# A hybrid S5/SGU block on one core: the first norm's sums as columns, spread by ones times diagonals

## Chip, cores and metric

One core of a Trainium2 chip runs the whole program. The metric is device time in microseconds (us), the median of several runs. PE is TensorE, DVE is VectorE, ACT is ScalarE, POOL is GpSimd, SP is SyncE.

## What is computed

A block on x (256 tokens, 1024 features) with a context ctx of the same size. The part that matters here is the first step, a modulated RMS norm of both, and the product with the first 512 columns of w_in:

```python
def rms_norm(x, g):
    x32 = x.astype(jnp.float32)
    y = x32 * lax.rsqrt(jnp.mean(x32 * x32, axis=-1, keepdims=True) + EPS)
    return y.astype(x.dtype) * g

mod = silu(c) @ w_ada + b_ada            # sh1, sc1, ga1, sh2, sc2, ga2
h  = rms_norm(x,  g_mix) * (1 + sc1)  + sh1
hc = rms_norm(ctx, g_mix) * (1 + sc1c) + sh1c
u, u_ctx = h @ w_in[:, :512], hc @ w_in[:, :512]
dt = exp(log_step); mag = exp(a_re * dt)   # S5 discretisation:
ab = mag * (cos(a_im * dt), sin(a_im * dt))
```

Behind it come an S5 recurrence over u and u_ctx, a spatial gating branch, the merge of the branches, a second norm and a convolutional feed-forward net, whose result is normed once more.

## The kernel before

Everything is float32, features on the partitions: x, ctx and h are 8 feature tiles of 128 partitions by 256 tokens. In `h_all` each tile k holds 512 columns, ctx in the first 256, x in the rest. The order of each engine is written out by hand; semaphores tie the engines together. `settle()` makes DVE wait for its own marked instructions.

The start, up to the product u:

- SP issues the transfers in the order they are wanted: x, ctx, then units of 1 MB: `early` (the modulation weights of tile k), the two units of u's weights (`U_INU`), and so on. ACT's queue loads `a_raw` and the small parameters.
- DVE (L936 to L958) works out the argument of the S5 sine as soon as `a_raw` and the first exponential are there: eight dependent instructions of 32 columns. ACT takes the exponentials and the sines (L707 to L726).
- The squares of x go to ACT (even tiles, L714) and DVE (odd tiles, L932), into the place where h will be. PE sums them over the partitions with ones as the weights (L350): 8 matmuls of 256 columns, each result on all partitions at once. Then ACT takes the root (L730), and the same is done for ctx (L714, L932, L350, L734). DVE takes the two reciprocals, 256 columns each (L1061).
- PE then makes the modulation rows of tiles 0 and 1 (L362, `first_rows`; one job is 8 matmuls with 32-column weights, four side by side), ACT copies them (L739), and PE turns them into columns (L381, `first_pick`).
- For each tile k DVE multiplies ctx and x by the reciprocals (L1065), waits for the pick, makes mod1 and scale1 (L1067, L1070), and does one piece of the S5 preparation (`discretise` at tile 0, `state_powers` at tile 1, `input_matrix` at tile 2, then products and sums of the source matrices). ACT applies scale and shift to both halves (L748) and copies the rows of tile k+2. PE adds tile k to the four banks of u (L392, 4 matmuls of 512 columns), with the rows of tile k+2 in the middle and the pick of tile k+1 ahead.
- POOL clears `b_pad` (L313) when the second job of modulation rows is done: `pool.wait_ge(s_ada_ps, 2)`.

The code around the sums on PE:

```python
for of, dst, at in ((s_sqx, bank[6], TOK), (s_sqc, bank[7], 0)):
    for k in range(KD):
        pe.wait_ge(of[k % 2], k // 2 + 1)
        mx = pe.matmul(dst[:, 0:TOK], ones[:, :], h_all[:, k, at:at + TOK], start=(k == 0), stop=(k == KD - 1))
    mx.then_inc(s_sq_used, 1)
```

A float32 matmul stands in the trace as two records, each with a weight load (PEld) of its own.

Of the kernel before, what the change touches and what calls it, by code (L numbers as in the profile page):

```python
# [19 lines left out]
ALU = mybir.AluOpType  # L20
ACT = mybir.ActivationFunctionType

P = 128
D = 1024
# [37 lines left out]
PAIRS_D = KF // 2  # L62
PRODUCT_BANK = {1: 4, 2: 5, 3: 6, 5: 7, 7: 3, 6: 0, 4: 1, 8: 2}
# [14 lines left out]
def build(nc, x_t, ctx_t, pk, s5raw, early_w, ring_w, up_w, ln, sgu_w, sgu_b, mod_w, c_row, g_row, out):  # L78
    with ExitStack() as ctx:
# [79 lines left out]
        rstd = sb("rstd", 512)  # L159
        power8 = rstd[:, :].rearrange("p (r e c) -> p r e c", r=2, e=BLK)  # L160
# [15 lines left out]
        bn = sb("bn", 2 * 6 + 2 * 2 + 4 + 1)  # L176
        token_sum, token_bias, token_std = bn[:, 0:5], bn[:, 5:8], bn[:, 8:10]
# [24 lines left out]
        s_sqx, s_sqc = [[sem(f"{name}_squares_by_{e}") for e in ("act", "dve")] for name in ("x", "ctx")]  # L202
# [53 lines left out]
        def _(sp):  # L256
# [48 lines left out]
        def _(pool):  # L305
# [5 lines left out]
                               pattern=[[-1, P]], channel_multiplier=1).then_inc(s_const, 1)  # L311
            pool.wait_ge(s_ada_ps, 2)
# [31 lines left out]
        def _(pe):  # L344

            pe.wait_ge(s_const, 1)
            for of, dst, at in ((s_sqx, bank[6], TOK), (s_sqc, bank[7], 0)):
                for k in range(KD):
                    pe.wait_ge(of[k % 2], k // 2 + 1)
                    mx = pe.matmul(dst[:, 0:TOK], ones[:, :], h_all[:, k, at:at + TOK], start=(k == 0), stop=(k == KD - 1))  # L350
                mx.then_inc(s_sq_used, 1)
# [14 lines left out]
            def first_rows(k):  # L366
                if k < 6:
                    pe.wait_ge(s_early[k], 16)
                else:
                    ring_ready(pe, U_ADA1 + k - 6)  # L370
                if k in (2, 3):
                    pe.wait_ge(s_std, k - 1)
                elif k >= 4:
                    pe.wait_ge(s_mod1, k - 3)
                modulation_rows(bank[4 + k % 4][:, 0:2 * P], early[k], s_ada_ps)

            def first_pick(k):

                pe.wait_ge(s_rows, k + 1)
                for a in range(2):  # L380
                    mx = pe.matmul(bank[4 + k % 4][:, 2 * P + 2 * a:2 * P + 2 * a + 2], rows1[:, k % 2, a * P:(a + 1) * P], par("pick"),  # L381
                                   start=True, stop=True)
                mx.then_inc(s_pick, 1)

            def u_of_tile(k):
                pe.wait_ge(s_h, 2 * (k + 1))
                for m in range(KS):
                    if m == KS // 2 and k + 2 < KD:
                        first_rows(k + 2)
                    if k == 0 and m % 2 == 0:  # L390
                        ring_ready(pe, U_INU + m // 2)
                    mx = pe.matmul(bank[m][:, :], ring[:, U_INU + m // 2, ((m % 2) * KD + k) * P:((m % 2) * KD + k + 1) * P],  # L392
# [253 lines left out]
            pe.wait_ge(s_std, 3)  # L646
# [49 lines left out]
        def _(act):  # L696
# [10 lines left out]
            act.activation(small[:, 0:DP], a_raw[:, 2 * DP:3 * DP], ACT.Exp).then_inc(s_trig, 1)  # L707
            act.wait_ge(s_trig_in, 1)
            act.activation(small[:, 2 * DP:3 * DP], small[:, DP:2 * DP], ACT.Exp).then_inc(s_trig, 1)

            def half_of_squares(src, at, done):

                for k in range(0, KD, 2):
                    act.activation(h_all[:, k, at:at + TOK], src[:, k, :], ACT.Square).then_inc(done, 1)  # L714

            act.wait_ge(s_x, 16)
            half_of_squares(x_sb, TOK, s_sqx[0])


# [4 lines left out]
            act.wait_ge(s_trig_in, 2)  # L724
            act.activation(small[:, 5 * DP:6 * DP], small[:, 4 * DP:5 * DP], ACT.Sin).then_inc(s_trig, 1)
            act.activation(small[:, 6 * DP:7 * DP], small[:, 4 * DP:5 * DP], ACT.Sin, scale=0.5).then_inc(s_trig, 1)  # L726
# [781 lines left out]
```

## Time and profile before

| | |
|---|---|
| median of 3 runs | 490.46 us (490.07 to 492.64) |
| the profiled execution, its own time | 488.6 us |
| its span, first to last instruction | 486.4 us |
| PE busy | 459.5 us, 94% of the span |
| DVE busy | 389.7 us, 80% |
| ACT busy | 104.0 us, 21% |
| POOL busy | 43.3 us, 9% |
| mean granted PE clock | 0.985 |

A busy share is an average over the whole program. The chain of work that ended last says which engine's work sets the end in each stretch, and the timeline says how much room the others had there. The prediction compares with the profiled execution's own time, 2.2 us above its span.

### The profile page before, as it was taken

Reading aid. Unit: us, or ns where it says so; the run is one execution under the profiler, and the core shown is the slowest. Engines: PE = TensorE matmul, PEld = TensorE weight load, DVE = VectorE, ACT = ScalarE, POOL = GpSimd, SP = SyncE. Lnnn points to the kernel's source line nnn. Section 1 sums busy time; section 2 is a strip of 40 time slices with the busy share of each in tenths; the row PEclk is TensorE's granted clock in tenths of the full one; section 3 lists DMA queues with packets and bytes.
Section 4 is the critical chain, followed back from the end, with each engine's and each line's share of the span. In section 5 each row is a group of like instructions: output and inputs, shape, how many; then the busy total and the mean of one; then the engine's idle time right before and its main releaser. Section 6 shows DMA issues by size and latency. Waiting matters only on the chain.

```text
span 486.4 us, 7769 instructions
## 1 busy us (share of the span) xinstructions
PE 459.5 (94%) x2660; PEld 351.1 (72%) x2660; DVE 389.7 (80%) x815; ACT 104.0 (21%) x195; POOL 43.3 (9%) x74
## 2 busy tenths in 40 slices
PE   3799999999999899989999999999999999879994
PEld 2444456899888788878878888888888885334463
DVE  3699999999999867951057999999999997199735
ACT  5322345043122143001062101110111012100002
POOL 0100020004030322000000011110110111000000
PEclk9999999999999999999999999999999999979998
DMA  8991499545999999844998344434433442000002
GB/s 335 424 389 40 175 331 170 195 154 97 109 307 413 394 369 408 329 170 147 411 422 327 123 169 174 146 121 166 172 120 140 171 172 86 0 0 1 0 0 86
DMA packets 21786, 96.87 MB, mean 199 GB/s; under 512 B 6464, under 2 KB 7104, under 8 KB 12928
## 3 DMA queue, kind: packets, MB, share of 16 engines
q1 hardware_dynamic: 14880, 74.70, 42.7%
q0 software_dynamic: 5488, 20.19, 13.1%
q10 hardware_dynamic: 1392, 1.63, 0.9%
q8 instruction: 18, 0.29, 0.2%
q14 instruction: 8, 0.07, 0.1%
HBM read 93.91 MB, written 2.59 MB: 198 GB/s over the span
## 4 chain that ended last, share of the span: by engine, by line
PE 90%; DVE 5%; issue 1%; ACT 1%; DMA 1%; DVEq 0%; ACTq 0%
PE bank L658 30%; PE bank L669 12%; PE bank L466 12%; PE bank L392 6%; PE bank L623 6%; PE bank L574 6%; PE bank L441 3%; PE bank L426 3%; PE bank L350 2%; PE bank L362 2%; PE bank L455 2%; PE bank L555 1%; PE bank L414 1%; PE bank L592 1%; DMA a_raw<-s5raw 1%
## 5 line engine op out<-in xcount | busy, mean ns | idle before, releaser
L658 PE MATMUL bank<-h_all,s_region 128*128 128x256 f32 x704 | 152.4, 379 | 0.7 <-ACT ctx_region L867 0.7
L658 PEld LDWEIGHTS bank<-h_all,s_region 128*128 128x128 f32 x704 | 133.6, 190 | 19.2 <-ACT ctx_region L867 1.1
L1332 DVE SCALAR_TENSOR_TENSOR ctx_region<-ctx_region,pk_sb 128x189 f32<-128x189 f32 (+2 forms) x352 | 127.5, 434 | 0.2 <-DVE ctx_region L1332 0.2
L466 PE MATMUL bank<-h_all,ring_region 128*128 128x256 f32 x256 | 57.9, 388 | 0.0
L466 PEld LDWEIGHTS bank<-h_all,ring_region 128*128 128x128 f32 x256 | 49.5, 194 | 7.6 <-issue 0.6
L669 PE MATMUL bank<-s_region,ring_region 128*128 128x512 f32 (+1 forms) x132 | 47.6, 521 | 0.0
L669 PEld LDWEIGHTS bank<-s_region,ring_region 128*128 128x128 f32 x132 | 25.1, 190 | 22.2 <-issue 21.0
L867 ACT ACTIVATE ctx_region<-bank 128x512 f32<-128x512 f32 x22 | 13.1, 597 | 124.6 <-PE bank L658 68.2
L916 DVE TENSOR_TENSOR s_region<-s_region,power 128x2048 f32<-128x2048 f32 (+1 forms) x16 | 38.0, 2419 | 0.1
L1247 DVE SCALAR_TENSOR_TENSOR s_region<-s_region 128x1024 f32<-128x1024 f32 x28 | 33.3, 1221 | 1.7 <-DMA s_region<-mod_w 1.2
L392 PE MATMUL bank<-h_all,ring_region 128*128 128x512 f32 x64 | 30.8, 611 | 2.0 <-ACT h_all L748 2.0
L1322 DVE TENSOR_SCALAR ctx_region<-ctx_region,pk_sb 128x256 f32<-128x256 f32 x44 | 21.1, 521 | 12.0 <-ACT ctx_region L867 10.8
L339 POOL TENSOR_TENSOR ring_region<-gates,ctx_region 128x256 f32 x22 | 16.3, 740 | 159.9 <-ACT gates L872 159.9
L623 PE MATMUL bank<-h_all,ring_region 128*128 128x256 f32 x128 | 28.2, 380 | 1.4 <-DVE h_all L1277 1.4
L574 PE MATMUL bank<-z_region,ring_region 128*128 128x256 f32 x128 | 28.0, 379 | 0.0
L623 PEld LDWEIGHTS bank<-h_all,ring_region 128*128 128x128 f32 x128 | 24.2, 190 | 5.0 <-issue 1.8
L574 PEld LDWEIGHTS bank<-z_region,ring_region 128*128 128x128 f32 x128 | 24.2, 190 | 3.3
L1290 DVE SCALAR_TENSOR_TENSOR x_region<-bank,mod,x_region 128x256 f32<-128x256 f32 x8 | 3.5, 480 | 25.5 <-PE bank L623 25.5
L392 PEld LDWEIGHTS bank<-h_all,ring_region 128*128 128x128 f32 x64 | 11.1, 190 | 13.6 <-issue 11.6
L332 POOL DMA_DIRECT2D s_region<-mod_w x28 | 14.7, 530 | 39.2 <-DVE s_region L1247 39.1
L350 PE MATMUL bank<-h_all,ones 128*128 128x256 f32 x32 | 9.4, 450 | 8.2 <-ACT h_all L714 8.1
L669 PE MATMUL bank<-s_region,z_region 128*128 128x512 f32 x22 | 12.3, 724 | 5.1 <-DVE z_region L1345 5.1
(204 smaller groups left out, 474.8 us busy)
## 6 DMA issues: line engine op xcount, KB each, us to landing
s_region<-up_w SPq DMA_DIRECT2D x33, 1024.0 KB, 4.8
ring_region<-ring_w SPq DMA_DIRECT2D x27, 1024.0 KB, 8.2
s_region<-mod_w POOLq DMA_DIRECT2D x28, 512.0 KB, 8.2
s_region<-early_w SPq DMA_DIRECT2D x4, 1024.0 KB, 21.5
gates<-early_w SPq DMA_DIRECT2D x2, 1024.0 KB, 12.2
s_region<-k_scratch POOLq DMA_DIRECT2D x8, 256.0 KB, 12.4
x_region<-x_t SPq DMA_DIRECT2D x1, 1024.0 KB, 5.1
ctx_region<-ctx_t SPq DMA_DIRECT2D x1, 1024.0 KB, 7.4
```

The source lines that it names most:

```text
L339: pool.tensor_tensor(ffn_act[:, bass.ds(i * 2 + b, 1), :].rearrange("p a t -> p (a t)"), silu_sb[:, b, :], conv[:, b, TOK:2 * TOK], ALU.mu ...
L350: mx = pe.matmul(dst[:, 0:TOK], ones[:, :], h_all[:, k, at:at + TOK], start=(k == 0), stop=(k == KD - 1))
L392: mx = pe.matmul(bank[m][:, :], ring[:, U_INU + m // 2, ((m % 2) * KD + k) * P:((m % 2) * KD + k + 1) * P], h_all[:, k, :], start=(k == 0) ...
L466: mx = pe.matmul(bank[5 - j % 2][:, mm * TOK:(mm + 1) * TOK], ring[:, u % RING, (mm * KD + k) * P:(mm * KD + k + 1) * P], h_x[:, k, :], st ...
L574: mx = pe.matmul(bank[PROJ_BANK[m % 4]][:, (1 - half) * TOK:(2 - half) * TOK], ring[:, u % RING, t * P:(t + 1) * P], src[:, k, :], start=( ...
L623: mx = pe.matmul(bank[OUT_BANK[i]][:, mm * TOK:(mm + 1) * TOK], ring[:, u % RING, (mm * KD + k) * P:(mm * KD + k + 1) * P], merged[:, k, : ...
L658: mx = pe.matmul(bank[s % 3][:, half * TOK:(half + 1) * TOK], up_ring[:, s, (half * KD + k) * P:(half * KD + k + 1) * P], h2[:, k, :], sta ...
L669: mx = pe.matmul(bank[PRODUCT_BANK[n]][:, cols], lhs(i), rhs(i)[:, cols], start=(i == 0), stop=(i == PAIRS_D - 1))
L916: mark(dve.tensor_tensor(o, a, b, op))
L1247: dve.scalar_tensor_tensor(out=mod_tile[t % MTS], in0=mod_tile[t % MTS], scalar=1.0, in1=c_bc, op0=ALU.mult, op1=ALU.mult, accum_out=mod_s ...
L1322: dve.tensor_scalar(dst[half], src[half], cw[:, tile[half], 4], par("conv_b")[:, tile[half]], ALU.mult, ALU.add).then_inc(s_conv, 1)
L1332: dve.scalar_tensor_tensor(out=o, in0=a, scalar=cw[:, tile[half], (dy + 1) * 3 + dx + 1], in1=o, op0=ALU.mult, op1=ALU.add).then_inc(s_con ...
```

## The change

It does the following:

- The squares of ctx no longer wait for the root of x. ACT squares x's even tiles, DVE x's odd tiles and then six tiles of ctx, POOL tiles 3 and 7 of ctx.
- PE takes the squares as the weights and one column of ones as the moving operand: for each tile and each half of 128 tokens one matmul of one column, 32 in all. The sums stand as 4 columns of bank 6, with tokens on the partitions.
- One root and one reciprocal on 128x4; DVE multiplies the identity by each of the 4 columns (4 diagonals, 128x512 in all), and one matmul with ones as weights spreads them over all partitions into bank 7. The norm products read that bank.
- The argument of the sine moves from ahead of the squares to behind tile 0's scale, `discretise` from tile 0 to tile 1, in front of `state_powers`. ACT's sines follow tile 0's h.
- The modulation rows use three banks instead of four, as bank 7 is taken.
- A unit of u's weights holds four feature tiles for all outputs instead of two outputs for all feature tiles, so tiles 0 to 3 need only the first one. The second one is issued four transfers later.

Of the diff, with what is cut marked by dots (the waits on `s_std` and `s_sq_used` further down count one less):

```diff
+POOL_SQUARES = (3, 7)
+ROW_BANKS = (4, 5, 6)
...
+        rcol = bn[:, 0:4]
...
             sp.dma_start(early[0], early_w[0]).then_inc(s_early[0], 16)
-            for u in (U_INU, U_INU + 1):
-                sp.dma_start(ring[:, u, :], ring_w[u]).then_inc(s_ring[u], 16)
-            sp.dma_start(early[1], early_w[1]).then_inc(s_early[1], 16)
+            sp.dma_start(ring[:, U_INU, :], ring_w[U_INU]).then_inc(s_ring[U_INU], 16)
+            for k in range(1, 3):
+                sp.dma_start(early[k], early_w[k]).then_inc(s_early[k], 16)
             sp.dma_start(m_region[:, 2304:2304 + 1024], s5raw[:, 3 * DP:3 * DP + 1024]).then_inc(s_braw, 16)
-            for k in range(2, 6):
+            sp.dma_start(early[3], early_w[3]).then_inc(s_early[3], 16)
+            sp.dma_start(ring[:, U_INU + 1, :], ring_w[U_INU + 1]).then_inc(s_ring[U_INU + 1], 16)
+            for k in range(4, 6):
                 sp.dma_start(early[k], early_w[k]).then_inc(s_early[k], 16)
...
+            pool.wait_ge(s_ctx, 16)
+            for k in POOL_SQUARES:
+                pool.tensor_tensor(h_all[:, k, 0:TOK], ctx_sb[:, k, :], ctx_sb[:, k, :], ALU.mult).then_inc(s_sqc[1], 1)
             pool.wait_ge(s_ada_ps, 2)
             pool.memset(b_pad, 0.0).then_inc(s_pad, 1)
...
-            for of, dst, at in ((s_sqx, bank[6], TOK), (s_sqc, bank[7], 0)):
-                for k in range(KD):
-                    pe.wait_ge(of[k % 2], k // 2 + 1)
-                    mx = pe.matmul(dst[:, 0:TOK], ones[:, :], h_all[:, k, at:at + TOK], start=(k == 0), stop=(k == KD - 1))
-                mx.then_inc(s_sq_used, 1)
+            def column_sums(k, at, c0):
+                for h in range(2):
+                    mx = pe.matmul(bank[6][:, c0 + h:c0 + h + 1], h_all[:, k, at + h * P:at + (h + 1) * P], ones[:, 0:1],
+                                   start=(c0 == 2 and h + k == 0), stop=(k == KD - 1), skip_group_check=True)
+                return mx
+
+            for k in range(KD):
+                pe.wait_ge(s_sqx[k % 2], k // 2 + 1)
+                column_sums(k, TOK, 2)
+            for k in range(KD):
+                if k in POOL_SQUARES:
+                    pe.wait_ge(s_sqc[1], POOL_SQUARES.index(k) + 1)
+                else:
+                    pe.wait_ge(s_sqc[0], k + 1 - sum(p < k for p in POOL_SQUARES))
+                mx = column_sums(k, 0, 0)
+            mx.then_inc(s_sq_used, 1)
+            pe.wait_ge(s_rdiag, 1)
+            pe.matmul(bank[7][:, :], ones[:, :], rstd_diag, start=True, stop=True).then_inc(s_rbc, 1)
...
-                if k in (2, 3):
-                    pe.wait_ge(s_std, k - 1)
-                elif k >= 4:
-                    pe.wait_ge(s_mod1, k - 3)
-                modulation_rows(bank[4 + k % 4][:, 0:2 * P], early[k], s_ada_ps)
+                if k == 2:
+                    pe.wait_ge(s_std, 1)
+                elif k >= 3:
+                    pe.wait_ge(s_mod1, k - 2)
+                modulation_rows(bank[ROW_BANKS[k % 3]][:, 0:2 * P], early[k], s_ada_ps)
...
             act.wait_ge(s_sq_used, 1)
-            act.activation(rstd[:, TOK:2 * TOK], bank[6][:, 0:TOK], ACT.Sqrt, scale=1.0 / D, bias=EPS).then_inc(s_std, 1)
...
+            act.activation(rcol, bank[6][:, 0:4], ACT.Sqrt, scale=1.0 / D, bias=EPS).then_inc(s_std, 1)
...
+                if k == 0:
+                    act.wait_ge(s_trig_in, 2)
+                    act.activation(small[:, 5 * DP:6 * DP], small[:, 4 * DP:5 * DP], ACT.Sin).then_inc(s_trig, 1)
+                    act.activation(small[:, 6 * DP:7 * DP], small[:, 4 * DP:5 * DP], ACT.Sin, scale=0.5).then_inc(s_trig, 1)
...
+            dve.wait_ge(s_std, 1)
+            mark(dve.reciprocal(rcol, rcol))
+            settle()
+            dve.wait_ge(s_const, 2)
+            for j in range(4):
+                ins = dve.tensor_scalar(rstd_diag[:, j * P:(j + 1) * P], ident[:, :], rcol[:, j:j + 1], None, ALU.mult)
...
+            dve.wait_ge(s_rbc, 1)
             for k in range(KD):
                 for src, off in ((ctx_sb, 0), (x_sb, TOK)):
-                    dve.tensor_tensor(h_all[:, k, off:off + TOK], src[:, k, :], rstd[:, off:off + TOK], ALU.mult).then_inc(s_norm, 1)
+                    dve.tensor_tensor(h_all[:, k, off:off + TOK], src[:, k, :], bank[7][:, off:off + TOK], ALU.mult).then_inc(s_norm, 1)
...
                 if k == 0:
+                    trig_args()
+                elif k == 1:
                     discretise()
-                elif k == 1:
                     state_powers()
```

How the instructions stand, engine by engine. On PE, at the very start before (L350 is the sums, L362 rows, L381 picks, L392 u):

```order
L350 MATMUL bank<-h_all,ones 128x256 x16
L362 MATMUL bank<-gates,c_pad 32x256 x16
L381 MATMUL bank<-pk_sb,merge_tmp 128x2 x4
L392 MATMUL bank<-h_all,ring_region 128x512 x2
L362 MATMUL bank<-s_region,c_pad 32x256 x8
```

and in the changed kernel (L361 sums, L376 the spreading matmul, L387 rows, L406 picks, L417 u):

```order
L361 MATMUL bank<-ones,h_all 128x1 x32
L376 MATMUL bank<-rstd,ones 128x512
L387 MATMUL bank<-gates,c_pad 32x256 x16
L406 MATMUL bank<-pk_sb,merge_tmp 128x2 x4
L417 MATMUL bank<-h_all,ring_region 128x512 x2
L387 MATMUL bank<-s_region,c_pad 32x256 x8
```

The first two jobs of rows now stand behind the spreading matmul, not right behind the sums. On DVE, from the start to tile 0's scale and what follows it, before (L932 squares, L1065 norm, L1067 mod1, L1070 scale1):

```order
L916 TENSOR_TENSOR small<-a_raw,small 128x32
L919 TENSOR_SCALAR small<-small 128x32 x2
L954 SCALAR_TENSOR_TENSOR small<-small 128x32 x4
L958 TENSOR_SCALAR small<-small 128x32
L932 TENSOR_TENSOR h_all<-x_region 128x256 x4
L932 TENSOR_TENSOR h_all<-ctx_region 128x256 x4
L1061 RECIPROCAL rstd<-rstd 128x256 x2
L1065 TENSOR_TENSOR h_all<-ctx_region,rstd 128x256
L1065 TENSOR_TENSOR h_all<-x_region,rstd 128x256
L1067 TENSOR_TENSOR mod<-bank,pk_sb 128x4
L1070 TENSOR_SCALAR scale<-mod,pk_sb 128x2
L916 TENSOR_TENSOR small<-small 128x32
```

and in the changed kernel (L950 and L954 squares, L1080 diagonals, L1089 norm, L1091 mod1, L1094 scale1):

```order
L950 TENSOR_TENSOR h_all<-x_region 128x256 x4
L954 TENSOR_TENSOR h_all<-ctx_region 128x256 x6
L1076 RECIPROCAL bn<-bn 128x4
L1080 TENSOR_SCALAR rstd<-ident,bn 128x128 x4
L1089 TENSOR_TENSOR h_all<-ctx_region,bank 128x256
L1089 TENSOR_TENSOR h_all<-x_region,bank 128x256
L1091 TENSOR_TENSOR mod<-bank,pk_sb 128x4
L1094 TENSOR_SCALAR scale<-mod,pk_sb 128x2
L931 TENSOR_TENSOR small<-a_raw,small 128x32
L934 TENSOR_SCALAR small<-small 128x32 x2
L975 SCALAR_TENSOR_TENSOR small<-small 128x32 x4
L979 TENSOR_SCALAR small<-small 128x32
```

The eight instructions of the sine's argument have moved from ahead of all squares to between tile 0's scale and tile 1's norm.

## Rows read from the trace of the kernel before

**Rows 1.** The page: the chain that ended last, by engine.

```profile
PE 90%; DVE 5%; issue 1%; ACT 1%; DMA 1%; DVEq 0%; ACTq 0%
```

**Rows 2.** That chain in order of time: start us, us, what.

```profile
8.63 4.51 PE bank L350 x14
...
13.90 3.73 PE bank L350 x16
...
18.08 1.76 DVE rstd L1061
...
22.73 1.98 PE bank L392 x4
```

**Rows 3.** Weight loads: timeline of PEld in three windows, then line L350's durations.

```profile
7.28 0.29 PEld L350 LDWEIGHTS bank<-h_all,ones 128*128 128x128 f32 x1 [7.28 <-issue]
...
7.28 0.50 PEld L350 LDWEIGHTS bank<-h_all,ones 128*128 128x128 f32 x2 [7.28 <-issue]
...
19.56 0.52 PEld L381 LDWEIGHTS bank<-pk_sb,merge_tmp 128*128 128x128 f32 x4 [0.41 <-issue]
...
L350 PEld LDWEIGHTS bank<-h_all,ones x32: 186/190/338, 7.3 to 17.0; 128*128 128x128 f32 x32
```

**Rows 4.** Windows: PE, PEld, DVE, ACT, POOL busy (x), PE clock, DMA share, GB/s.

```profile
8.60:11.00 2.40, 2.37 (x6) 1.92 (x7) 2.33 (x7) 2.37 (x5) 0.00 (x0) 1.00 1.01 427
...
19.50:22.70 3.20, 1.24 (x12) 1.04 (x8) 3.00 (x15) 1.47 (x3) 1.80 (x1) 1.00 1.01 422
165.20:168.00 2.80, 0.66 (x14) 0.47 (x14) 1.58 (x5) 0.00 (x0) 0.60 (x2) 1.00 1.00 404
168.20:171.40 3.20, 3.20 (x9) 2.45 (x9) 3.11 (x5) 0.90 (x2) 1.30 (x3) 0.50 1.04 421
...
429.20:434.30 5.10, 5.10 (x6) 2.12 (x7) 5.10 (x2) 0.00 (x0) 0.00 (x0) 0.50 0.00 0
```

**Rows 5.** Timeline of all engines, the start: start us, us, instruction [idle before].

```profile
6.06 0.23 ACT L707 ACTIVATE small<-a_raw 128x32 f32<-128x32 f32 x1 [3.03 <-DMA a_raw<-s5raw]
...
7.16 0.87 DVE L954 SCALAR_TENSOR_TENSOR small<-small 128x32 f32<-128x32 f32 x4
...
9.50 1.43 DVE L932 TENSOR_TENSOR h_all<-ctx_region 128x256 f32<-128x256 f32 x4
...
17.55 2.08 PE L362 MATMUL bank<-gates,c_pad 128*32 128x256 f32 x32
...
18.56 0.59 PEld L362 LDWEIGHTS bank<-gates,c_pad 128*32 128x32 f32 x16 [0.42 <-DMA gates<-early_w]
...
19.73 1.80 POOL L313 MEMSET gates<- 128x2048 f32 x1 [17.85 <-PE bank L362]
...
20.73 0.82 DVE L1070 TENSOR_SCALAR scale<-mod,pk_sb 128x2 f32<-128x2 f32 x1
```

**Rows 6.** Nearest rows for a product on POOL and a wide scale on DVE.

```profile
L339 POOL TENSOR_TENSOR ring_region<-gates,ctx_region 128x256 f32 x22 | 16.3, 740 | 159.9 <-ACT gates L872 159.9
...
74.25 0.28 DVE L919 TENSOR_SCALAR small<-rstd 128x256 f32<-128x256 f32 x1
```

**Rows 7.** Timeline of the stage of u: DVE, ACT and PEld at tiles 2, 4, 7.

```profile
29.25 0.42 DVE L1065 TENSOR_TENSOR h_all<-ctx_region,rstd 128x256 f32<-128x256 f32 x1
...
30.12 0.23 DVE L1070 TENSOR_SCALAR scale<-mod,pk_sb 128x2 f32<-128x2 f32 x1
...
31.14 1.08 ACT L748 ACTIVATE h_all<-h_all,mod,scale 128x256 f32<-128x256 f32 x2
...
32.88 0.30 PEld L392 LDWEIGHTS bank<-h_all,ring_region 128*128 128x128 f32 x2
...
40.75 0.23 DVE L1070 TENSOR_SCALAR scale<-mod,pk_sb 128x2 f32<-128x2 f32 x1
...
43.04 0.30 PEld L392 LDWEIGHTS bank<-h_all,ring_region 128*128 128x128 f32 x2
...
53.40 0.16 DVE L1067 TENSOR_TENSOR mod<-bank,pk_sb 128x4 f32<-128x4 f32 x1 [0.59 <-PE bank L381]
```

More of the change, by code:

```diff
@@ L201, in build @@
         s_sq, s_sq_used = sem("squares_ready"), sem("squares_used")
-        s_sqx, s_sqc = [[sem(f"{name}_squares_by_{e}") for e in ("act", "dve")] for name in ("x", "ctx")]
+        s_sqx = [sem(f"x_squares_by_{e}") for e in ("act", "dve")]
+        s_sqc = [sem(f"ctx_squares_by_{e}") for e in ("dve", "pool")]
+        s_rdiag, s_rbc = sem("reciprocal_diagonals_ready"), sem("reciprocals_spread")
         s_std = sem("std_ready")
@@ L380, in first_pick @@
                 for a in range(2):
[L381 removed]
+                    mx = pe.matmul(bank[ROW_BANKS[k % 3]][:, 2 * P + 2 * a:2 * P + 2 * a + 2], rows1[:, k % 2, a * P:(a + 1) * P], par("pick"),
                                    start=True, stop=True)
@@ L926, in _ @@
             t0, t1, t2, t3, k_re, k_im, den, turns = (col(i) for i in range(7, 15))
-            def half_of_squares(src, at, done):
-                for k in range(1, KD, 2):
-                    dve.tensor_tensor(h_all[:, k, at:at + TOK], src[:, k, :], src[:, k, :], ALU.mult).then_inc(done, 1)
             dve.wait_ge(s_raw, 16)
@@ L936, in _ @@
             dve.tensor_tensor(re_dt, are, dt, ALU.mult).then_inc(s_trig_in, 1)
-            tt(phase, aim, dt, ALU.mult)
-            settle()
-            ts(turns, phase, 1.0 / TWO_PI, None, ALU.mult)
-            settle()
-            ts(t0, turns, ROUND_MAGIC, ROUND_MAGIC, ALU.add, ALU.subtract)
-            rest, parts = TWO_PI, []
-            for _ in range(3):
-                e = np.floor(np.log2(rest))
-                part = np.floor(rest / 2.0 ** (e - 7)) * 2.0 ** (e - 7)
-                parts.append(float(part))
-                rest -= part
@@ L949, in _ @@
-            parts.append(float(rest))
-            cur = phase
-            for i, part in enumerate(parts):
-                settle()
-                nxt = (t1, t2, t1, t2)[i]
-                mark(dve.scalar_tensor_tensor(out=nxt, in0=t0, scalar=-part, in1=cur, op0=ALU.mult, op1=ALU.add))
-                cur = nxt
-            settle()
-            dve.tensor_scalar(red, cur, float(np.float32(3.1415925)), float(np.float32(-3.1415925)), ALU.min, ALU.max).then_inc(s_trig_in, 1)
-            dve.wait_ge(s_x, 16)
@@ L961, in _ @@
-            half_of_squares(x_sb, TOK, s_sqx[1])
-            dve.wait_ge(s_ctx, 16)
-            half_of_squares(ctx_sb, 0, s_sqc[1])
+            dve.wait_ge(s_x, 16)
+            for k in range(1, KD, 2):
+                dve.tensor_tensor(h_all[:, k, TOK:2 * TOK], x_sb[:, k, :], x_sb[:, k, :], ALU.mult).then_inc(s_sqx[1], 1)
+            dve.wait_ge(s_ctx, 16)
+            for k in range(KD):
+                if k not in POOL_SQUARES:
+                    dve.tensor_tensor(h_all[:, k, 0:TOK], ctx_sb[:, k, :], ctx_sb[:, k, :], ALU.mult).then_inc(s_sqc[0], 1)
@@ new lines, in trig_args @@
+            def trig_args():
+                tt(phase, aim, dt, ALU.mult)
+                settle()
+                ts(turns, phase, 1.0 / TWO_PI, None, ALU.mult)
+                settle()
+                ts(t0, turns, ROUND_MAGIC, ROUND_MAGIC, ALU.add, ALU.subtract)
+                rest, parts = TWO_PI, []
+                for _ in range(3):
+                    e = np.floor(np.log2(rest))
+                    part = np.floor(rest / 2.0 ** (e - 7)) * 2.0 ** (e - 7)
+                    parts.append(float(part))
+                    rest -= part
+                parts.append(float(rest))
+                cur = phase
+                for i, part in enumerate(parts):
+                    settle()
+                    nxt = (t1, t2, t1, t2)[i]
+                    mark(dve.scalar_tensor_tensor(out=nxt, in0=t0, scalar=-part, in1=cur, op0=ALU.mult, op1=ALU.add))
+                    cur = nxt
+                settle()
+                dve.tensor_scalar(red, cur, float(np.float32(3.1415925)), float(np.float32(-3.1415925)), ALU.min, ALU.max).then_inc(s_trig_in, 1)
```

50 lines of the change are left out of this document (22 added, 28 removed).

## The prediction

> **What bounds the kernel now.** I read the chain of work that ended last first: TensorE (PE) holds 90% of it [rows 1]. So only time before PE's first unbroken stretch, or a new gap in it, can move the end. Then the same chain in order of time for the start [rows 2]: two blocks of norm sums end at 17.6, ScalarE's root and VectorE's (DVE's) reciprocal of 256 columns (1.76) follow, and at 22.73 the first matmul of u starts. From there the chain stays on PE. Call 22.73 U. The timeline of all engines [rows 5] shows what else stands ahead of U: the two jobs of modulation rows, 2.08 us, end at 19.63 (R), GpSimd's (POOL's) clearing of b_pad starts on the second and runs 1.80 us, and the tiny scale instruction of tile 0 takes 0.82 us and ends at 21.56, 0.03 behind the clearing. The step from R to U is thus 3.1 us, and it hangs on the clearing.
>
> **Price of the sums.** Removed: 16 matmuls of 256 columns with ones as weights, 32 records on PE, 3.73 us for the 16 records of ctx, 4.51 us for the last 14 of x, in which the speed changes [rows 2]. Added: 32 matmuls of one column whose weights are 128x128 of squares, 64 records. The nearest rows are the picks (L381), two columns behind a 128x128 weight load: four loads in 0.52 us, (0.52-0.19)/3 = 0.11 from start to start, with 0.19 the usual length of such a load by itself [rows 3]. Early in the program the first load takes 0.29 and two take 0.50, so one more costs 0.21: half speed [rows 3]. The clock column says 1.00 there as everywhere at the start [rows 4], so I take the level from the durations: lower level (1.2 GHz) at 7.3, upper level (2.4 GHz) at 19.6. So the sums cost 64 x 0.11 = 7.1 us at the upper and 64 x 0.213 = 13.6 us at the lower level. PE does them end to end, because it is the slower side: ScalarE and DVE start squares right behind their first instruction of 6.06 to 6.6 [rows 5], as the trigonometric chain (eight steps of 0.22, [rows 5]: 4 in 0.87) has moved away; first square ready at 6.6, PE starts at 6.7. DVE's six squares of ctx (0.36 each, ctx was there by 9.50, [rows 5]) end by 11.7, POOL's two (0.74 each, [rows 6]) by 11.0; PE is then still in x at the lower level.
>
> **The clock decides T, the end of the sums.** Before, PE left the lower level at about 11: 16 records of 256 columns in 3.73 us are 0.22 each at the upper level, twice that at the lower, and the 14 of x in 4.51 us [rows 2] are 6 slow and 8 fast ones; 6 also start in 8.6 to 11.0 [rows 4]. If the clock rises at 11.1 again: (11.1-6.7)/0.213 = 21 loads, 43 more at 0.11 = 4.8, plus 0.3 for the last matmul: T = 16.2. A rise at 9 gives 15.2, at 13.5 gives 17.4, none gives 6.7+13.6+0.2 = 20.5. (Then the rise came 2.5 us after PE's work at 8.63, at 429.2 PE worked over 5 us without one [rows 4]; from 6.7 on that makes 9 to 13.)
>
> **From T to U.** Before, R was T+2.0, since the rows stood right behind the sums, and the reciprocal ran beside them [rows 2, 5]. Now PE waits for root (0.25), reciprocal of 4 columns (0.2), four 128x128 products with the identity (0.22 for 32 columns to 0.28 for 256 alone [rows 5, 6], overlapped about 0.15 each, 0.6) and hops: 1.1 us. The spread of 512 columns holds PE 0.9 (two such matmuls take 1.98, [rows 2]), then two row jobs, 2.1. R = T+4.1. The second early unit, which PE took up only at 18.56 [rows 5], is one transfer earlier and no limit for a second job at T+3. The clearing still starts at R (the edit leaves its wait on the second row job), the scale of tile 0 again falls into it, so U = R+3.1 = T+7.2. Before it was T+5.1. Squares of ctx that no longer wait for the root of x, and the two reciprocals of 1.75 us, are saved; 2.1 us of serial tail come back for them. With T = 16.2, U = 23.4: **+0.7 us**.
>
> **The moved chain.** The trigonometric arguments (8 x 0.22 = 1.74 us) now stand on DVE between tile 0's scale and tile 1's norm, and everything on DVE behind is 1.74 later against U; moving the discretisation one place down changes only what is between tile 0 and 2. Slack: tile 2's scale ends at 30.35, ScalarE needs 0.03+1.08 for both halves, so h could be there at 31.46; PE wants it at 32.88 [rows 7]. 31.46+1.74 = 33.20: PE waits 0.3. Tile 4: scale ends 40.98, h 42.09+1.74 = 43.83 against 43.04+0.3: another 0.5. Tiles 3 and 5 to 7 have more room; at tile 7 DVE waited 0.59 for its pick [rows 7], so it ends some 0.4 later against PE than before, which I count as nothing, with 0.5 as upper bound. **+0.8 us.** Reading the reciprocals from PSUM: 0, bound +-0.05 for each of 16 products. ScalarE's sines with their table load lie between tile 0's h and the rows of tile 2, 3 us that it waits anyway: 0. Three row banks instead of four: the rows of tile k+2 want only mod1 of tile k-1, ready a tile earlier: 0. Weights of u by feature tile: same matmuls, the second unit is wanted four tiles, 20 us, later and stands only four transfers of 2.5 us further back: 0. Of the rest of SP's queue, the input matrix's raw values (half a transfer) move one unit back and are wanted at tile 2, over 10 us after they land: 0. POOL's clearing stands behind its two squares, over by 11, and starts at about 20: 0. On ScalarE the second exponential comes behind the squares of x and is read only at tile 1: 0.
>
> Sum: +0.7+0.8 = +1.5 us on the profiled execution, 488.6 us of its own time (span 486.4). That is 1.9 under the median of the three runs, 490.46; I add the 1.5 to the median: **492.0 us**, +0.3%. A measurement here tells about 0.5% (2.45 us) from no change.
>
> **Rivals.** *A, the forecast:* clock rises during the sums as before. For it: while PE had nothing but picks of 0.11 per load and gaps (19.5 to 22.7, 1.24 us busy) the column stayed at 1.00, and the first two matmuls of u ran at the upper level (1.98 us, [rows 2]); it fell only after a stretch with 0.66 of 2.8 us busy [rows 4]. Rises at 9 to 13.5 and the bounds give U = 22.4 to 24.6, 490.9 to 493.6. Chance 0.53.
>
> *B, slower:* loads with one column each don't bring the upper level. No row shows a rise under such work; both rises that the column shows came under matmuls of 256 and 512 columns, with 0.50 for all of 168.2 to 171.4 and of 429.2 to 434.3 [rows 4]. Then T = 20.5, spread from 21.6 at half speed (the 3.0 us to R become 5.6, drains aside); if half speed lasts 4 us of them, between those two stretches, R = 21.6+4+0.9 = 26.5, U = 29.6, +6.9, and +0.8: 498.2; to 500 if u's first tiles are slow too. It decides as soon as the rise comes after 15. Chance 0.35.
>
> *C, the loads hide:* a one-column matmul costs next to nothing and the load of the next weights passes under it, as loads do under 256 columns in the old sums (16 records in 3.73 us, none of it for loads [rows 2]). The picks' 0.11 us [rows 3] speak against it. Then the squares set T: 11.7+0.3 = 12.0, R = 16.1 (4.1 behind T; the second unit, 1 MB at 427 GB/s = 2.5 us before 18.56, is there at 16.1, so at least 17.1), U = 20.2, -2.5+0.8 = -1.7: 488.8, and 488.0 if the clearing misses the scale. Chance 0.12. [...]
>
> **Numbers.** Predicted 492.0, own range of A 490.9 to 493.6. The 8-in-10 range must take in A and B and the edge of C: 488.8 to 500.0. Faster by over 0.5% (under 488.0): 0.08 of C and 0.02 of A. Slower (over 492.9): 0.35 of B, 0.11 of A. Within: 0.40 of A, 0.04 of C. That gives 0.10, 0.44, 0.46.
>
> **What would show it.** The column sums: 64 loads, 0.21 apart and then 0.11 (A), 0.21 to the end at 20.5 (B), under 0.1 (C). U at 23.4, T+7.2. The clearing of b_pad over tile 0's scale. PE waits on h of tiles 2 and 4, 0.3 and 0.5. Wrong would be a U under 22, a scale of tile 0 that runs free, or no wait at tile 2.

## The result, and the profile after

The changed kernel takes **499.34 us** at the median of four runs (494.98 to 499.48), against 490.26 for the kernel before: ratio 1.0175, 95% interval 1.0126 to 1.0224. It is slower, by 1.3 to 2.2%. The predicted point was 492.0. 499.34 lies inside the range of 488.8 to 500.0, but only because that range was drawn to take in rival B; it is 5.7 us above the upper end of the forecast's own range (493.6). The profiled run took 499.33 us; its span is 497.4 where it was 486.4, so 11.0 us are to be found.

First the page of the kernel after: span, the clock row, and the chain that ended last by engine [rows 1].

```profile
span 497.4 us, 7820 instructions
...
PEclk9979999999999979999999999999999999979998
...
PE 91%; DVE 5%; issue 1%; ACT 1%; DMA 1%; DVEq 0%; ACTq 0%
```

PE still holds the chain. What is new is a dip of the clock in the third slice (25 to 37 us). The chain in order of time (start us, us, what), from the first square to tile 1 of u, answers to [rows 2]:

```profile
6.67 13.80 PE bank L361 x64
...
20.91 0.89 DVE rstd L1080 x4
...
21.84 2.07 PE bank L376 x2
23.91 2.61 PE bank L387 x32
26.52 0.55 PE bank L406 x4
...
27.29 1.17 DVE scale L1094
...
28.48 1.10 ACT h_all L759 x2
...
29.63 3.78 PE bank L417 x4
33.41 1.87 PE bank L387 x16
```

The 64 one-column records fill 13.80 us without a break. The first four records of u (two matmuls) take 3.78 us where they took 1.98 [rows 2], and the next row job 1.87 where a later one takes 1.00: half speed. The windows (busy us and count of PE, PEld, DVE, ACT, POOL, then granted clock, DMA share, GB/s) show the same from 28.9 on, as [rows 4] did for later stretches:

```profile
7.00:20.00 13.00, 13.00 (x63) 13.00 (x62) 3.80 (x9) 3.56 (x7) 1.60 (x2) 1.00 1.02 424
...
28.90:35.50 6.60, 5.87 (x21) 2.06 (x22) 5.74 (x37) 2.47 (x6) 0.00 (x0) 0.50 0.99 409
35.70:40.00 4.30, 4.30 (x24) 1.94 (x27) 4.02 (x16) 1.00 (x3) 0.00 (x0) 1.00 0.04 16
```

The first line says 1.00 although 62 loads start in 13.0 us, 0.21 each. As in the prediction, the column is no witness before its first fall; the durations are. The timeline (start us, us, instruction) shows what stood beside the sums and beside tile 0's scale, as [rows 5, 6]:

```profile
6.64 13.73 PEld L361 LDWEIGHTS bank<-ones,h_all 128*128 128x128 f32 x64 [6.64 <-issue]
...
8.47 2.93 DVE L954 TENSOR_TENSOR h_all<-ctx_region 128x256 f32<-128x256 f32 x6 [0.60 <-DMA ctx_region<-ctx_t]
...
8.52 1.60 POOL L322 TENSOR_TENSOR h_all<-ctx_region 128x256 f32<-128x256 f32 x2 [6.64 <-DMA ctx_region<-ctx_t]
...
26.62 1.80 POOL L324 MEMSET gates<- 128x2048 f32 x1 [16.51 <-PE bank L387]
...
27.29 1.16 DVE L1094 TENSOR_SCALAR scale<-mod,pk_sb 128x2 f32<-128x2 f32 x1
```

The squares end at 11.4 and never hold PE. The scale of tile 0 ends at 28.45, 0.03 behind the clearing.

**Where the 11.0 us are**, all read off the chains: T, the end of the sums, went from 17.6 to 20.47 (+2.85). From T to U, the first matmul of u, it takes 9.16 instead of 5.1 (+4.05), so U went from 22.73 to 29.63. Tile 1 of u follows tile 0 after 7.96 instead of 5.10 (+2.86). The last matmul of u starts at 69.50 instead of 59.74, with the step between tiles unchanged (5.08) behind tile 1. What follows it takes 427.92 instead of 426.64 (+1.28): a stretch at clock 0.50, which began at 168.1 and lasted 3.4 us before [rows 4], now begins at 175.6 and lasts 6.8.

The last two terms, 2.86 and 1.28, are low stretches whose length changes from kernel to kernel (the list at the end), so they are less surely the work of this change than the 6.90 us of U. The shortest of the four runs, 494.98 us, points the same way: its mean granted clock is 0.985 where the other three have 0.975. As an estimate from these means, it spent some 10 us less at half speed; its trace wasn't kept, so where stays open.

### The profile page after: what moved, and what is told of

Read it like the earlier page. It is cut to its first block, busy times and chain, and to the rows that moved or that the text cites. A ratio compares the mean times of both kernels' runs of the same rounds, so it can differ in the third digit from the quotient of the medians.

```text
span 497.4 us, 7820 instructions
## 1 busy us (share of the span) xinstructions
PE 470.3 (95%) x2694; PEld 360.6 (73%) x2694; DVE 389.1 (78%) x820; ACT 103.5 (21%) x191; POOL 45.8 (9%) x76
## 4 chain that ended last, share of the span: by engine, by line
PE 91%; DVE 5%; issue 1%; ACT 1%; DMA 1%; DVEq 0%; ACTq 0%
PE bank L683 29%; PE bank L694 12%; PE bank L491 12%; PE bank L417 6%; PE bank L648 6%; PE bank L599 6%; PE bank L466 3%; PE bank L361 3%; PE bank L451 3%; PE bank L387 2%; PE bank L580 2%; PE bank L480 2%; PE bank L439 1%; PE bank L617 1%; DMA a_raw<-s5raw 1%
## 5 line engine op out<-in xcount | busy, mean ns | idle before, releaser
L417 PE MATMUL bank<-h_all,ring_region 128*128 128x512 f32 x64 | 32.8, 645 | 2.0 <-ACT h_all L759 2.0
L350 POOL TENSOR_TENSOR ring_region<-gates,ctx_region 128x256 f32 x22 | 17.2, 780 | 159.0 <-ACT gates L887 159.0
L417 PEld LDWEIGHTS bank<-h_all,ring_region 128*128 128x128 f32 x64 | 11.8, 202 | 14.6 <-issue 12.5
L361 PE MATMUL bank<-ones,h_all 128*128 128x1 f32 x64 | 13.8, 352 | 6.7 <-ACT h_all L735 6.7
L361 PEld LDWEIGHTS bank<-ones,h_all 128*128 128x128 f32 x64 | 13.7, 332 | 6.6 <-issue 6.6
```

Of the source, the lines that this page charges most:

```text
L350: pool.tensor_tensor(ffn_act[:, bass.ds(i * 2 + b, 1), :].rearrange("p a t -> p (a t)"), silu_sb[:, b, :], conv[:, b, TOK:2 * TOK], ALU.mu ...
L361: mx = pe.matmul(bank[6][:, c0 + h:c0 + h + 1], h_all[:, k, at + h * P:at + (h + 1) * P], ones[:, 0:1], start=(c0 == 2 and h + k == 0), st ...
L417: mx = pe.matmul(bank[m][:, :], ring[:, U_INU + k // 4, ((k % 4) * KS + m) * P:((k % 4) * KS + m + 1) * P], h_all[:, k, :], start=(k == 0) ...
```

## The experiments

Times of an experiment are the median of its runs against the kernel before on the same chip, whose medians were 489.59, 490.68 and 490.32 in the three batches. Two theories stood against each other at first. **W**: it is the width of the moving operand; one column per load doesn't bring the upper level of the clock. **S**: it is the serial form, that is, the number of loads and the tail of diagonals and spread.

### Wider moving operand, same loads

```diff
-  mx = pe.matmul(bank[6][:, c0 + h:c0 + h + 1], h_all[...], ones[:, 0:1], ...)
+  mx = pe.matmul(bank[6][:, (c0 + h) * 128:(c0 + h + 1) * 128], h_all[...], ones[:, 0:128], ...)
-  act.activation(rcol, bank[6][:, 0:4], ACT.Sqrt, ...)
+  act.activation(rcol, bank[6][:, 0:512:128], ACT.Sqrt, ...)
```

> The changed kernel with 128 equal columns of ones as the moving operand instead of one, so the same 64 weight loads, and each sum stands in 128 equal columns of which the root reads one. Theory W (one-column matmuls do not bring PE to its upper level, wider ones do): the loads go from 0.21 to 0.11 apart at about 11, the sums end at 16.2 instead of 20.5, u starts at about 23.4 instead of 29.6, and the run takes 492, 6 to 8 us less than the changed kernel. Rival L (weight loads themselves hold PE at the lower level, whatever streams): the sums end at 20.5 again and the time is that of the changed kernel, 499.

Measured: 490.81 against 489.59, ratio 1.0018 (0.9986 to 1.0049). The chain of this kernel:

```profile
6.59 9.43 PE bank L361 x64
...
17.38 1.12 PE bank L376 x2
18.51 1.86 PE bank L387 x32
...
21.14 1.16 DVE scale L1094
...
23.47 2.81 PE bank L417 x4
```

Its windows, same columns as above:

```profile
7.00:10.50 3.50, 3.50 (x18) 3.50 (x18) 2.91 (x7) 3.44 (x7) 1.60 (x2) 1.00 1.00 416
...
11.00:16.00 5.00, 5.00 (x45) 4.81 (x44) 0.30 (x1) 0.00 (x0) 0.00 (x0) 1.00 1.00 423
```

The loads are the same 64; only the columns behind each are 128 times as many, and PE does *more* work in 4.4 us less. At first 0.19 each, then 0.11: the level rises between 10.5 and 11. Spread and rows then run at the upper level too (1.12 instead of 2.07, 1.86 instead of 2.61). W holds; had the weight loads themselves kept the lower level (rival L), the sums would have ended at 20.5 again. U at 23.47 is what the prediction gave for a rise (23.4).

### Sums in row form, all else of the change kept

```diff
-  column_sums(k, TOK, 2)
+  mx = pe.matmul(bank[7][:, TOK:2 * TOK], ones[:, :], h_all[:, k, TOK:2 * TOK], ...)
...
-  pe.matmul(bank[7][:, :], ones[:, :], rstd_diag, ...).then_inc(s_rbc, 1)
...
-  mark(dve.reciprocal(rcol, rcol))
+  mark(dve.reciprocal(rstd[:, TOK:2 * TOK], rstd[:, TOK:2 * TOK]))
+  dve.wait_ge(s_std, 1)
+  mark(dve.reciprocal(rstd[:, 0:TOK], rstd[:, 0:TOK]))
```

> The changed kernel with the sums and their spread undone (ones as the weights, 256 columns, two roots and two reciprocals of 256 columns), all else kept: squares on three engines, sine's argument late, units' order. Theory W (the loss is in how the sums run on PE and in the tail behind them): sums end at 15.7, the rows of tiles 0 and 1 at 17.8, u starts at 20.9, PE waits 0.3 and 0.5 on tiles 2 and 4: 489.5. Rival (the loss comes from the moved sine or the order of the transfers): 497 to 499 stay.

Measured: 487.51 against 489.59, ratio 0.9963 (0.9941 to 0.9986): faster than both kernels. Chain:

```profile
6.55 5.44 PE bank L361 x16
11.99 3.47 PE bank L368 x16
15.48 0.39 ACT rstd L740
...
15.89 1.76 DVE rstd L1072
...
20.41 3.63 PE bank L409 x4
```

The three-engine squares bring the sums in two blocks back to back, T = 15.46 instead of 17.6, and the reciprocal of x runs under the sums of ctx. U is 20.41. Here T to U takes 4.95, with the clearing in it (tile 0's scale takes 0.68 us beside it). So the squares and the order of transfers are good for something, and the column form is what costs. The rival, a loss that stays at 497 to 499 because of the moved sine or the transfers, is refuted. The waits expected at tiles 2 and 4 don't show: tile 1 starts 6.74 behind tile 0, the others 5.08 apart.

### One-column sums with the level raised ahead of them

Thirteen matmuls of 128 columns, ones by ones, whose result nobody reads, are put ahead of the sums of the changed kernel.

```diff
   pe.wait_ge(s_const, 1)
+  for _ in range(13):
+      pe.matmul(bank[7][:, 0:P], ones[:, :], ones[:, :], start=True, stop=True)
```

> The changed kernel with 13 matmuls of ones with ones, 128 columns, ahead of the sums, their result unused, while PE waits for the first squares. If one-column matmuls can hold the upper level once it is there: loads 0.11 apart all through, sums end at 13.8, u starts at 21.0, 490. If they cannot (theory W): the level falls some us into the sums, which end between 16 and 19.5, u starts at 24 to 28, 493 to 498.

Measured: 494.72 against 489.59, ratio 1.0125 (1.0075 to 1.0175). Windows:

```profile
7.00:10.00 3.00, 3.00 (x30) 3.00 (x29) 2.35 (x6) 2.95 (x6) 1.51 (x2) 1.00 1.02 425
...
10.20:17.00 6.80, 6.80 (x34) 6.80 (x33) 1.17 (x4) 0.34 (x2) 0.00 (x0) 0.50 1.01 425
```

and of its chain:

```profile
6.89 10.39 PE bank L363 x64
...
27.22 3.65 PE bank L419 x4
```

From 7.0 to 10.0 the loads are 0.10 apart: the upper level was there, and one column doesn't slow the load. At 10.1 the clock falls, with PE and PEld busy without a gap by the trace, and 34 records take 6.8 us. One-column matmuls didn't hold the level here either. The low stretch lasts 13.7 us: through the rest of the sums, which end at T = 17.28, through the spread and most of the rows, to 23.8. U is 27.22, T + 9.94.

### The moved sine by itself

The kernel before, with only the argument of the sine and the two sines moved to where the change has them, and the discretisation one tile down.

```diff
-  (the eight steps of the sine's argument ahead of the squares)
...
   if k == 0:
-      discretise()
+      trig_args()
   elif k == 1:
-      state_powers()
+      discretise()
+      state_powers()
```

> The kernel before with only the sine's argument moved behind tile 0's scale and the discretisation to tile 1. Theory of the prediction: u starts as before (22.7, held by the second early unit), PE waits 0.3 on h of tile 2 and 0.5 on that of tile 4, 491.1, +0.8. Rival (ScalarE's sines and the discretisation are hidden in full): no wait, 490.3; second rival (DVE stays late to the end of the stage): over 1.5 us more.

Measured: 490.01 against 489.59, ratio 1.0019 (0.9997 to 1.004). The forecast of +0.8 us can't be told from no change by this median, and the trace doesn't bear on it either. The clock fell at 21.7 for 6.8 us, so tile 1 started 7.95 behind tile 0, and no wait on h is seen at tiles 2 and 4: the slow tile gave DVE more time than the sine took. The last matmul of u starts at 62.43 instead of 59.74, yet what follows is 2.3 us shorter (424.35), as there is no low stretch near 168 us at all. A test of a wait has to hold the clock still.

### Holding the clock, and moving the clearing

The row form, with six unread matmuls of 128 columns in the gap ahead of u, and the clearing of b_pad held to the sixth row job.

```diff
-  pool.wait_ge(s_ada_ps, 2)
+  pool.wait_ge(s_ada_ps, 6)
...
+  for _ in range(6):
+      pe.matmul(bank[7][:, 0:P], ones[:, :], ones[:, :], start=True, stop=True)
```

> The changed kernel with the old row form of the sums, the clearing of b_pad moved from the second to the sixth job of modulation rows, and six matmuls of ones with ones (128 columns, result unused) between the picks and the first matmul of u. Theory: the scale of tile 0 takes 0.2 instead of 0.7 us, u starts at 19.9 instead of 20.4, its first tile runs at the upper level (four records in 1.98 us instead of 3.63), and only now the moved sine shows: PE waits 0.3 on h of tile 2 and 0.5 on h of tile 4. In all about 1.5 us under the row form alone: 486. Rival: the fill does not keep the level, the first tile stays slow, no waits, 0.5 us gained.

Measured: 487.53 against 490.68, ratio 0.9918 (0.9885 to 0.9952). Span 485.6 to the 485.4 of the row form alone, so in its own terms nothing was gained (the expectation of 486 missed by 1.5); the better ratio comes from a kernel before that took 1.1 us longer on this chip. Its timeline says why:

```profile
25.28 1.96 PE L412 MATMUL bank<-h_all,ring_region 128*128 128x512 f32 x4
...
29.84 1.09 ACT L756 ACTIVATE h_all<-h_all,mod,scale 128x256 f32<-128x256 f32 x2 [1.14 <-DVE scale L1085]
...
30.98 0.70 PE L412 MATMUL bank<-h_all,ring_region 128*128 128x512 f32 x1 [0.48 <-ACT h_all L756]
...
39.17 1.80 POOL L324 MEMSET gates<- 128x2048 f32 x1 [29.00 <-PE bank L379]
...
40.21 0.79 DVE L1085 TENSOR_SCALAR scale<-mod,pk_sb 128x2 f32<-128x2 f32 x1
...
42.17 0.70 PE L412 MATMUL bank<-h_all,ring_region 128*128 128x512 f32 x1 [0.84 <-ACT h_all L756]
```

Tile 1 starts 5.10 behind tile 0 (6.74 in the row form alone): the level stayed up, which saved 1.6. U came 0.2 earlier. Then tile 2 starts 0.6 late and tile 4 1.0 late: the 1.6 are gone. With the clock held, DVE's work ahead of tiles 2 and 4 is on the path, as predicted. But 0.56 of tile 4's 1.0 is my own edit: the late clearing now covers the scale of tile 4 (0.79 instead of 0.23). What is left is 0.6 + 0.45, about 1.05 us. It is put down to the moved sine here; the version further down, in which no tile waits, bears that out. Of the 0.6 at tile 2, 0.18 is DVE idle until ScalarE's sines are there:

```profile
21.82 0.19 DVE L928 TENSOR_TENSOR small<-small 128x32 f32<-128x32 f32 x1 [0.18 <-ACT small L760]
```

### The same with the sine's argument ahead of the squares

```diff
+  trig_args()      (ahead of DVE's squares of x, as in the kernel before)
...
-      trig_args()
-  elif k == 1:
       discretise()
+  elif k == 1:
       state_powers()
```

> The run before this one with the sine's argument back ahead of DVE's squares and the discretisation back at tile 0. If the step of 1.74 us is what would make PE wait, there are no waits at tiles 2 and 4 here; DVE's squares of x come 1.7 later, the sums end about 1 us later (16.5), u starts at 20.9: 486.2, even with the run before within 0.5. Rival: waits at tiles 2 and 4 in both, then they come from something else.

Measured: 490.39 against 490.68, ratio 1.0004 (0.9974 to 1.0034): the expectation of 486.2 missed by 4.2 us, and the time is 2.9 above the run before it, not within 0.5. The waits from 16 to 75 us (who waited for whom: us, times, longest):

```profile
DVE small L928 <- ACT small L760: 2.8, 1, 2.8
...
PE bank L412 <- ACT h_all L756: 2.3, 2, 1.4
```

I had moved the argument and left the sines on ScalarE behind tile 0's h. The discretisation of tile 0 waits 2.8 us for them and holds tile 1's norm behind it: tile 1 starts 1.6 late. The squares start late as well (U 21.18 instead of 20.18). Tile 2 doesn't wait, but tile 4 starts 1.0 late here too. As a test of the moved sine it is flawed; it shows that argument, sines and discretisation must move together.

### The clearing by itself

The kernel before, with the same one line for the clearing.

> The kernel before with only the clearing of b_pad moved to the sixth job of modulation rows. If the clearing holds up tile 0's scale: the scale takes 0.23 instead of 0.82 us and u starts 0.6 earlier, at 22.1. Rival: the scale is slow by itself, 0.8 us, and u starts at 22.7. DVE's products of 2048 columns beside the clearing keep their 2.28 us.

Measured: one run, 488.39 against 490.68; a single run doesn't tell this from no change. The timeline does tell:

```profile
20.82 0.23 DVE L1070 TENSOR_SCALAR scale<-mod,pk_sb 128x2 f32<-128x2 f32 x1
...
40.45 2.28 DVE L1007 TENSOR_TENSOR s_region<-s_region 128x2048 f32<-128x2048 f32 x1
...
40.54 1.80 POOL L313 MEMSET gates<- 128x2048 f32 x1 [38.66 <-PE bank L362]
```

Tile 0's scale takes 0.23 instead of 0.82 [rows 5], and U is 22.22 instead of 22.73 (T + 4.50 instead of T + 5.10). At 40.54 the clearing runs beside a wide two-input product on DVE, which keeps its 2.28 us. The Trainium skill, SBUF — State Buffer, section "Who interferes with whom", says that GpSimd and VectorE share one pair of ports, that a tensor_scalar can contend for it, where whoever issues first keeps it for the whole instruction, and that a product of two SBUF inputs contends with an instruction of GpSimd that reads SBUF, not with one that only writes. The traces agree: 0.68 to 1.16 us instead of 0.23 for the scale beside the clearing, where the scale ends 0.02 to 0.03 us behind the clearing (the kernel before, the changed one and the row form); 2.28 unchanged for the product.

### Column form with wide operand, clearing late, clock held

The wide form of the first experiment with the same two edits (fillers in bank 3, five of them).

> The changed kernel with 128 columns of ones in the sums, the clearing moved and five filling matmuls ahead of u. Against the wide form alone: scale 0.23 instead of 1.16 us, u at 22.5 instead of 23.5, first tile at the upper level: 488.5. Against the row form with the same two edits it should be 2.6 us slower in the start of u, which is what the tail of diagonals and spreading costs where the clock plays no part.

Measured: 491.88 against 490.68, ratio 1.0026 (1.0001 to 1.0051). Chain:

```profile
6.68 9.55 PE bank L361 x64
...
17.60 1.13 PE bank L376 x2
...
21.36 0.24 DVE scale L1097
```

With clearing and clock out of the way, T, the end of the first line, is 16.23 and U 22.77: 6.54 us, against 15.68 to 20.18 = 4.50 in the row form. So S has a part too: with the level up, the diagonals and the spread cost 2.0 us of serial tail, and the sums end 0.5 later. The late clearing again covers tile 4's scale (0.80), and tiles 2 and 4 start 0.6 and 1.0 late. As a time, the expectation of 488.5 missed by 3.4 us. By the profiles, U came 0.7 earlier than in the wide form alone and tile 0 saved 1.6; the two late tiles took 1.6 back, and the low stretch near 170 lasts 6.8 us where it lasted 3.4 in the wide form alone.

### A version that beats both, with and without the fillers

Row sums, clearing late, the sine's argument on DVE between the squares of x and of ctx, the sines ahead of the first root, discretisation at tile 0; once with the six fillers, once without.

```diff
   (squares of x)
+  trig_args()
   (squares of ctx)
...
+  act.activation(small[...], small[...], ACT.Sin).then_inc(s_trig, 1)
+  act.activation(small[...], small[...], ACT.Sin, scale=0.5).then_inc(s_trig, 1)
   preload_sqrt()
```

> Row form, clearing at the sixth row job, six filling matmuls ahead of u, and the sine's argument on DVE between the squares of x and those of ctx, the sines on ScalarE ahead of its first root, the discretisation back at tile 0. If the moved argument alone made PE wait (0.6 at tile 2 and 1.0 at tile 4 in the run with the same other edits and the argument late): no waits here, u starts at the same 20.2 since DVE has 0.6 us idle there before ctx lands and its squares stay ahead of PE, tiles 5.1 apart from the first to the last, last matmul of u at 57.2: 1.6 us less, 485.9. Rival: the squares of ctx become late and the sums end over 1 us later, nothing gained.

> The run before this one without the six filling matmuls. If the fill is what keeps PE at its upper level: the first tile of u takes 1 to 2 us more (tile 1 starts 6.7 us behind tile 0 instead of 5.1) and the time is 1.5 longer. Rival: the level falls or stays without regard to the fill, times within 0.5 of each other.

Measured: 487.12 against 490.32 with fillers, ratio 0.9939 (0.9917 to 0.9961); 487.01 without, 0.9936 (0.9915 to 0.9956). Chain with fillers:

```profile
6.64 5.91 PE bank L361 x16
12.55 3.47 PE bank L368 x16
...
20.52 1.98 PE bank L412 x4
```

No tile waits; they are 5.1 apart from the first, and the last matmul of u starts at 57.54 instead of 59.74. The run with the same other edits and the sine late had waits at tiles 2 and 4, so they come from where the argument, the sines and the discretisation stand. (DVE is early enough here that the clearing misses tile 4's scale as well.) Without the fillers tile 1 comes 6.74 behind tile 0 and the last starts at 59.34. Yet the times are equal: in the profiled run with fillers the low stretch near 165 us lasts 6.8 us, without them 3.4, and the parts behind u take 428.56 and 427.31. That 1.2 of the 1.8 us go there is read from one profile of each; whether fillers bring this about or it fell so, these runs don't settle. Nor do the medians show the 1.6 us that were expected from the moved sine: the ratios to the kernel before are 0.9918 in the version with the sine late and 0.9939 and 0.9936 here, with intervals that overlap.

### The two transfer edits

In the row form only the order of the transfers is taken back; the u weights stay by feature tile. Both edits together are put into the kernel before.

```diff
 (row form, order taken back)
...
-  for k in range(1, 3): sp.dma_start(early[k], ...)
+  for u in (U_INU, U_INU + 1): sp.dma_start(ring[:, u, :], ...)
+  sp.dma_start(early[1], ...)
```

> The changed kernel with the sums in row form and SP's queue in the old order, both units of u's weights ahead of the second early unit. If the early sums are worth something only with the new order: the second row job starts when the unit lands, at 18.5, instead of 16.6, u starts at 22.5 instead of 20.4. Rival: the unit is early enough, u starts at 20.4.

> The kernel before with the new order of the transfers and the weights of u by feature tile, nothing else. Its sums end at 17.6 and the unit lands about 16, so nothing on the path moves: u starts at 22.6 to 22.7, 490.4, no change. Rival: the second unit of u, four transfers later, holds tile 4 (44 us) up.

Measured in the row form: one run, 490.14, U 22.52 instead of 20.41. The timeline shows the second row job waiting for its unit:

```profile
18.34 0.59 PEld L377 LDWEIGHTS bank<-gates,c_pad 128*32 128x32 f32 x16 [2.56 <-DMA gates<-early_w]
```

In the kernel before: 490.76 against 490.32, ratio 1.001 (0.9984 to 1.0036), no change that shows, and no hold-up at tile 4. In its profile U is 23.34 instead of the 22.7 expected, because the loads of the sums kept half speed for longer (the block of x takes 5.45 us instead of 4.51) and T was 18.40. By U in one profile of each, the new order is worth 2.1 us in the row form, where the sums end early enough for that unit to be late.

## Why the prediction was right or wrong, point by point

**The level of the clock: wrong, and the main step.** The forecast took a rise at 11 "as before" (chance 0.53), so T = 16.2 and +0.7 us for U. There was no rise during the sums: T was 20.47 and U came 6.90 later. Rival B, at 0.35, is what happened. The forecast rested on the picks of 19.5 to 22.7, where the level stayed up; B rested on the rows that showed rises only under wide matmuls [rows 4]. That a short stretch of such work left the level up did not bear on whether 13 us of it would raise it. What the step cost is read from the wide form, which differs in the operand's width alone. Against the kernel before in its own batch it takes 1.2 us more and the changed kernel 9.1 more, so 7.9 us lie between them. By the profiles 6.2 of these are U (23.47 against 29.63); most of the rest is the two later low stretches, each 3.4 us there and 6.8 in the changed kernel, and that the width brings about those too isn't shown.

**Price of the sums: right.** 0.213 us per load at the lower level gave 20.5 for "no rise", measured T = 20.47. The 0.11 at the upper level was seen in the wide form (0.111) and in the first 3 us of the level-first kernel (0.10). Rival C, loads that hide, is refuted. The Trainium skill, TensorE: Matmul & The Clock Gate, section "Back-to-back issue gap", gives about 60 cycles, 25 ns, at the upper level for an isolated matmul of 1 to 64 columns, and says that in a stream of loads and matmuls both set the spacing. The traces agree with the second part: with a load of its own for each, the records are 0.10 us apart at the upper level and 0.213 at the lower, not 0.025.

**T to U: a size off by little at the upper level.** Predicted 7.2, measured 7.44 in the wide form; the four diagonals took 0.89 instead of 0.6. T was 0.2 earlier than the 16.2 predicted for a rise, so part of the good match of U, 23.47 for 23.4, is two small errors that cancel. In the changed kernel, partly at the lower level, 9.16: B had U at 29.6, measured 29.63, and B's 4 us of half speed behind the sums were about 3.6 (four loads of the rows in 0.43 us until 25.4, then twelve in 0.55). The clearing ran over tile 0's scale as forecast, with 1.16 us for it.

**The moved sine, +0.8: 0 in the changed kernel, 1.05 where it shows.** The forecast named "no wait at tile 2" as a sign of being wrong, and the changed kernel shows just that: tiles 1 and 2 are 5.08 apart. The lower level during tile 0 stretched that tile by 2.9 us, and the 1.74 us of the sine went under it. With the clock held, tiles 2 and 4 waited 0.6 and 0.45. The step is right in mechanism and a little small in size (0.3 and 0.5 forecast); one term it put at nothing, ScalarE's sines with their table load, kept DVE 0.18 us, and 0.26 in the changed kernel. It also forgot that it adds to B less than to A.

**What was missing from B's sum.** It had +6.9 for U, right, and +0.8 for the sine, which was 0. It left u's slow first tile (+2.86) to the edge of the range, "to 500 if u's first tiles are slow too", where it belonged in the sum; and it had nothing for a longer low stretch later (+1.28). And it was added to the median, 490.46, although the rows came from an execution of 488.6; against the profiled execution of the changed kernel, 10.7 us longer, B's +7.7 was 3.0 short, and the higher base made up 1.9 of them. So 498.2 stood for 499.34 partly by errors that cancel.

**The zeros.** Squares on three engines never held PE: right, though DVE's six of ctx took 2.93 us beside POOL's instead of 6 x 0.36. Weights by feature tile and the order of u's units: no change by themselves, right. "The second early unit is no limit" was right for the new order; with sums that end at 15.5 the old order cost 2.1 us.

## What to carry to other kernels

Before wide matmuls are turned into many narrow ones with full weight loads, cost them at the lower level of TensorE's clock, and cost the work behind them at that level too: here one column instead of 128 behind the same 64 loads cost 6.2 us up to the first matmul of u and 7.9 us in the median, and the wide operand itself cost nothing that shows. When the clock can differ between two versions, hold it still (a few unread matmuls in the gap) before a wait of half a microsecond is judged, since a slow stretch hides it. And a clearing that is moved out of one instruction's way can land in another's, as it did at tile 4: look where it went.

## What the runs showed of the hardware that was not expected

- With PE and its weight loads busy without a gap on one-column matmuls, the granted clock fell from the upper level at 10.1 us, 3.2 us into them, and was still low at their end at 17.28. In the changed kernel it stayed low for all 13.8 us of them. With 128 columns behind the same loads it rose between 10.5 and 11, some 4 us after the first.
- A gap of 1.5 to 2 us in PE ahead of u is followed by a low stretch of 0, 3.4 or 6.8 us in the profiles of different kernels, and one of 0, 3.4 or 6.8 us starts between 164 and 176 us. At tile 0 the stretch of 3.4 us cost 1.6 (row form) and that of 6.8 cost 2.9 (changed kernel), a little under half its length. Of the ten profiles without fillers two show no low stretch at tile 0 (the kernel before, and the same with the clearing late); none of the four with fillers shows one. So fillers go with a held level in every profile here, but the level can also stay up without them.
- VectorE's two-input operations lose time beside a product on GpSimd: in the version with the sine between the squares, four steps of 128x32 took 1.56 us beside POOL's squares, where they took 0.87 before [rows 5]. Six squares of ctx took 2.93 us beside them in the changed kernel, and 2.09 behind them in that version.

```profile
8.40 1.56 DVE L966 SCALAR_TENSOR_TENSOR small<-small 128x32 f32<-128x32 f32 x4
...
8.51 1.18 POOL L322 TENSOR_TENSOR h_all<-ctx_region 128x256 f32<-128x256 f32 x2 [6.63 <-DMA ctx_region<-ctx_t]
```
